# GpSimd makes the convolution's diagonals; buffers of the first head move; three orders change

## The diff under test

GpSimd instead of VectorE makes the diagonals, in 32 pieces of 512 columns instead of 16 of 1024; most pieces wait for a step of VectorE. POOL_INPUT gains (1, 1), (4, 0) and (4, 1). The pool matmuls go block by block. The rotation of the first key block (dve_kr) moves into the norm of the block before. VH, QT and QR move, the store of the latents gets one semaphore per block, and the first head's copies wait for fewer stores.

```diff
-POOL_INPUT = ((1, 0), (3, 2))
+POOL_INPUT = ((1, 0), (1, 1), (3, 2), (4, 0), (4, 1))
...
-        self.VH = [self.view(go + 29696 + i * 4224, (16, 132), BF16) for i in range(2)]
-        self.QT = [self.view(go + 38144 + i * 3072, (T,), BF16) for i in range(2)]
-        self.QR = [self.view(go + 44288 + i * 3072, (T,), BF16) for i in range(4)]
+        self.VH = [self.view(go + o, (16, 132), BF16) for o in (40064, 29696)]
+        self.QT = [self.view(go + 44288 + i * 3072, (T,), BF16) for i in range(2)]
+        self.QR = [self.view(go + o, (T,), BF16) for o in (50432, 53504, 33920, 36992)]
...
+    def pool_taps(self, e, n):
+        i, part = divmod(n, 8)
+        taps = self.VEC[:, CO_CW + 64 * i + 8 * part:CO_CW + 64 * i + 8 * part + 8]
+        o = e.tensor_tensor(out=self.DG[:, i, 512 * part:512 * part + 512].rearrange("p (k c) -> p k c", c=64),
+                            in0=self.IDB.unsqueeze(1).to_broadcast([128, 8, 64]), in1=taps.unsqueeze(2).to_broadcast([128, 8, 64]), op=ALU.mult)
+        if part == 7:
+            o.then_inc(*self.dg_done.up(i))
+
     def pool_mixer(self, e):
+        e.wait_ge(*self.idb_in.at(0))
+        e.wait_ge(*self.vec_in.at(0))
+        e.wait_ge(*self.ln_out.at((0, 1, 7)))
+        n = 0
+        for unit, (i, tb) in enumerate(self.UG):
+            e.wait_ge(*self.cglu.at((i, tb)))
+            for k in range(2):
+                self.pool_taps(e, n + k)
+            n += 2
+            if unit >= 2:
+                e.wait_ge(*self.ln_norm.at((0, 2, self.GATED[unit][-1])))
+                self.pool_taps(e, n)
+                n += 1
+        e.wait_ge(*self.ln_norm.at((0, 2, 7)))
+        while n < 32:
+            self.pool_taps(e, n)
+            n += 1
         e.wait_ge(*self.filled.at(('pw', 3, 2)))
...
-        for slot in (7, 8, 9, 10):
-            e.wait_ge(*self.filled.at(('y', 1, 2 * (slot - 7) + 1, 2)))
-            self.pool_w13(e, 1, slot)
+        for c in range(KC):
+            self.pool_ln_input(e, 1, 1, c)
+            if c % 2:
+                e.wait_ge(*self.filled.at(('y', 1, c, 2)))
+                self.pool_w13(e, 1, 7 + c // 2)
...
-        for gi in range(4):
-            for tb in range(NTB):
+        for tb in range(NTB):
+            for gi in range(4):
                 b, was = self.banks.take(('pw', gi, tb), self.pw_scaled, (gi, tb))
...
-    def dve_taps(self, e, i, part):
-        if i == 0 and part == 0:
-            e.wait_ge(*self.idb_in.at(0))
-            e.wait_ge(*self.ln_out.at((0, 1, 7)))
-        taps = self.VEC[:, CO_CW + 64 * i + 16 * part:CO_CW + 64 * i + 16 * part + 16]
...
-        for i in range(2):
-            for part in range(4):
-                self.dve_taps(e, i, part)
         for i, tb in self.UG_LAST:
             self.dve_cglu(e, i, tb)
-            for part in range(2):
-                self.dve_taps(e, 2 + i // 2, i % 2 * 2 + part)
...
     def pool_mla(self, e):
...
-        e.wait_ge(*self.krb_done.at(2))
+        e.wait_ge(*self.qn_done.at((2, 2)))
         for i in range(4):
             e.dma_start(out=self.QR[i][64:68, 0:1024], in_=self.dr['onehot']).then_inc(*self.onehot_in[i].up(0, 16))
+        e.wait_ge(*self.krb_done.at(2))
...
-        for slot in (7, 8, 9, 10):
-            e.wait_ge(*self.filled.at(('y', 4, 2 * (slot - 7) + 1, 2)))
-            self.pool_w13(e, 3, slot)
+        for tb in range(2):
+            for c in range(KC):
+                self.pool_ln_input(e, 4, tb, c)
+                if tb and c % 2:
+                    e.wait_ge(*self.filled.at(('y', 4, c, 2)))
+                    self.pool_w13(e, 3, 7 + c // 2)
...
+    def dve_kr(self, e, tb):
+        sl = slice(tb * TB, (tb + 1) * TB)
+        a1, a2 = self.TA[0][0:64, :], self.TA[1][0:64, :]
+        e.wait_ge(*self.kr_raw.at(tb))
...
+        e.tensor_tensor(out=a1, in0=self.KRraw[0:64, sl], in1=self.ROC[0:64, sl], op=ALU.mult).then_inc(*self.kr_cos.up(tb))
+        e.wait_ge(*self.filled.at(('krs', tb)))
+        e.tensor_tensor(out=a2, in0=self.ps[self.bank[('krs', tb)]][0:64, :], in1=self.ROS[0:64, sl], op=ALU.mult).then_inc(*self.kr_sin.up(tb))
+        e.wait_ge(*self.kr_sin.at(tb))
+        e.tensor_tensor(out=self.KRb[0:64, sl], in0=a1, in1=a2, op=ALU.add).then_inc(*self.krb_done.up(tb))
+
     def dve_mla_latents(self, e):
         for n in range(9):
             self.dve_ln_part(e, 3, 2, n, self.LATENT)
...
+            if n == 6:
+                self.dve_kr(e, 0)
...
     def act_attend(self, e):
-        self.latents_left(e)
+        e.wait_ge(*self.ckvb_done.at((1, 1)))
+        for tb in range(2):
+            e.wait_ge(*self.ockv_out[tb].at(0))
+        e.wait_ge(*self.qn_done.at((1, 2)))
         for kind, x in self.FIRST:
             self.act_ahead(e, kind, x, 0)
+        self.latents_left(e)
...
     def dve_attend(self, e):
-        self.latents_left(e)
-        for i in range(2):
-            o = e.memset(self.VH[i][:, :, 128:129], 1.0)
-        o.then_inc(*self.vh_ones.up(0))
+        e.wait_ge(*self.qn_done.at((2, 2)))
+        e.wait_ge(*self.krb_done.at(2))
+        e.memset(self.VH[0][:, :, 128:129], 1.0).then_inc(*self.vh_ones.up(0))
         for kind, x in self.FIRST:
             self.dve_ahead(e, kind, x, 0)
             if kind == 'r' and x % 2:
                 self.dve_rotated(e, x, 0)
+        self.latents_left(e)
+        e.memset(self.VH[1][:, :, 128:129], 1.0).then_inc(*self.vh_ones.up(1))
```

More of the change, by code:

```diff
@@ L274, in signals @@
         self.cckv_in, self.ckr_in = s('cckv_in'), s('ckr_in')
-        self.ockv_out, self.okr_out, self.y_out = s('ockv_out'), s('okr_out'), s('y_out')
+        self.okr_out, self.y_out = s('okr_out'), s('y_out')
+        self.ockv_out = [s('ockv_out%d' % tb) for tb in range(NTB)]
         self.filled = s('filled')
@@ L1120, in sp_mla @@
             e.wait_ge(*self.ckvf_done.at((tb, 1)))
-            e.dma_start(out=self.dr['ockvT'][:, sl].rearrange("(c p) t -> p c t", p=128), in_=self.CKVf[:, :, sl]).then_inc(*self.ockv_out.up(tb, 16))
+            e.dma_start(out=self.dr['ockvT'][:, sl].rearrange("(c p) t -> p c t", p=128), in_=self.CKVf[:, :, sl]).then_inc(*self.ockv_out[tb].up(0, 16))
             e.wait_ge(*self.kr_raw.at(tb))
@@ L1240, in dve_ckv_raw @@
         e.tensor_copy(out=self.CKVf[:, c, tb * TB:(tb + 1) * TB], in_=self.ps[self.bank[('lat', tb, 'k', c)]]).then_inc(*self.ckv_raw.up((tb, c)))
+    def dve_kr(self, e, tb):
+        sl = slice(tb * TB, (tb + 1) * TB)
+        a1, a2 = self.TA[0][0:64, :], self.TA[1][0:64, :]
+        e.wait_ge(*self.kr_raw.at(tb))
+        if tb:
+            e.wait_ge(*self.krb_done.at(0))
+        else:
+            e.wait_ge(*self.roc_in.at(0))
+            e.wait_ge(*self.ros_in.at(0))
+        e.tensor_tensor(out=a1, in0=self.KRraw[0:64, sl], in1=self.ROC[0:64, sl], op=ALU.mult).then_inc(*self.kr_cos.up(tb))
[3 more added lines that the diff above has]
+        e.tensor_tensor(out=self.KRb[0:64, sl], in0=a1, in1=a2, op=ALU.add).then_inc(*self.krb_done.up(tb))
     def dve_mla_latents(self, e):
@@ L1256, in dve_mla_latents @@
             e.wait_ge(*self.kr_raw.at(tb))
[L1257 to L1268, removed]
+            if tb == 1:
+                self.dve_kr(e, tb)
             e.wait_ge(*self.rms_rstd.at((tb, 'k')))
@@ L1410, in pe_values @@
             e.wait_ge(*self.o_done.at((h, i // 2 - 1) if i else (h - 1, 5)))
-        if g == 0:
-            e.wait_ge(*self.vh_ones.at(0))
+        if i == 0 and h < 2:
+            e.wait_ge(*self.vh_ones.at(h))
         n_cols = 129 if i < 8 else 128
@@ L1474, in latents_left @@
         e.wait_ge(*self.krb_done.at(2))
-        e.wait_ge(*self.ockv_out.at(2))
+        for tb in range(NTB):
+            e.wait_ge(*self.ockv_out[tb].at(0))
         e.wait_ge(*self.okr_out.at(2))
     def act_attend(self, e):
-        self.latents_left(e)
+        e.wait_ge(*self.ckvb_done.at((1, 1)))
+        for tb in range(2):
+            e.wait_ge(*self.ockv_out[tb].at(0))
+        e.wait_ge(*self.qn_done.at((1, 2)))
         for kind, x in self.FIRST:
             self.act_ahead(e, kind, x, 0)
+        self.latents_left(e)
         for g in range(72):
```

## What the kernel has to compute

```python
# layer 0: ffn -> [conv module | pooling] -> ffn ; layer 1: ffn -> latent attention -> ffn
x = layer_norm(ALPHA * x + w * gate * f(modulate(x, shift, scale)), g, b)
swiglu:  (silu(h @ w1) * (h @ w3)) @ w2
conv:    h = u * sigmoid(gate); h = depthwise_conv(h, 31 taps) + conv_b; silu(layer_norm(h))
pooling: (windowed mean (2, 4, 8, 16) of h - h) @ pool_w[gi], times pool_scale
mixer:   concat(conv, pooling) @ w_out
mla:     q = rms_norm(x @ w_dq) @ w_uq ; ckv, k_rope = x @ w_dkv ; ckv = rms_norm(ckv)
         k, v = ckv @ w_ukv ; rotate q_rope, k_rope ; softmax(q k^T) v, 8 heads, then @ w_o
outputs: y, and the normalised ckv and raw k_rope as the new cache
```

## The kernel as it stood

| what | us |
| --- | --- |
| median of 3 runs | 2035.41 |
| profiled execution | 2036.28 |
| its span, slowest core | 2034.7 |
| span of the other cores | 2023.3 to 2034.3 |
| TensorE busy | 1911.2 (94%) |
| VectorE busy | 883.2 (43%) |
| ScalarE busy | 788.3 (39%) |
| GpSimd busy | 345.9 (17%) |
| GpSimd, one tensor_tensor of 128x512 f32 (two lines), mean | 1.32 and 1.42 |

### Its profile

How to read it: one execution, slowest core, us unless ns; L and a number is a source line. 1 busy time by engine, 2 the same in 40 slices (tenths; PEclk the granted TensorE clock), 3 DMA queues, 4 the chain that set the end, 5 groups by cost and what they waited for, 6 DMA issues and landing times.

```text
span 2034.7 us, 31418 instructions; the slowest of 8 cores (2023.3 to 2034.7 us)
## 1 busy us (share of the span) xinstructions
PE 1911.2 (94%) x11195; PEld 932.0 (46%) x11195; DVE 883.2 (43%) x1357; ACT 788.3 (39%) x1189; POOL 345.9 (17%) x398
## 2 busy tenths in 40 slices
PE   2999999999879999999999999988999889999997
PEld 1444444446434444444444444434555434444446
DVE  1222224678574222246421115755776574212157
ACT  1222113455775111135511114556777485111135
POOL 1111015600110110145000024510000000000244
PEclk9999999999999999999999999988999999999999
DMA  9977764740332846516242220526777741422202
GB/s 179 198 126 106 111 94 74 117 77 2 53 57 50 133 81 111 95 36 94 41 73 50 43 43 1 90 55 118 134 134 138 130 82 28 76 50 43 43 37 89
DMA packets 162549, 167.52 MB, mean 82 GB/s; under 512 B 126360, under 2 KB 128860, under 8 KB 162144
## 3 DMA queue, kind: packets, MB, share of 16 engines
q0 software_dynamic: 31280, 119.22, 36.1%
q1 hardware_dynamic: 131120, 46.30, 10.8%
HBM read 245.83 MB, written 8.26 MB: 125 GB/s over the span
## 4 chain that ended last, share of the span: by engine, by line
PE 79%; DVE 6%; ACT 5%; DMA 5%; issue 4%; SPq 0%; POOL 0%; DVEq 0%; ACTq 0%; POOLq 0%
PE ps L698 43%; PE ps L712 22%; DMA big<-w_ada 3%; ACT big L1493 2%; PE ps L866 1%; PE ps L1468 1%; PE ps L821 1%; PE ps L375 1%; DMA big<-big 1%; DMA big<-xT 1%; PE ps L852 1%; PE ps L518 1%; PE ps L1181 1%; PE ps L1392 1%; PE ps L1393 1%
## 5 line engine op out<-in xcount | busy, mean ns | idle before, releaser
L698 PE MATMUL ps<-big 128*128 128x512 bf16 x4224 | 918.4, 379 | 4.1 <-DMA big<-w 3.2
L698 PEld LDWEIGHTS ps<-big 128*128 128x128 bf16 x4224 | 411.9, 98 | 499.3 <-issue 8.7
L757 DVE TENSOR_TENSOR big<-ps,big 128x512 bf16<-128x512 f32 x264 | 182.6, 692 | 689.5 <-PE ps L698 663.3
L712 PE MATMUL ps<-big 128*128 128x512 bf16 (+1 forms) x2288 | 459.7, 363 | 0.0
L738 ACT ACTIVATE big<-ps 128x512 f32<-128x512 f32 x264 | 157.3, 597 | 678.4 <-PE ps L698 678.4
L712 PEld LDWEIGHTS ps<-big 128*128 128x128 bf16 x2288 | 222.9, 98 | 230.6
L627 DVE SCALAR_TENSOR_TENSOR big<-ps,big 128x512 f32<-128x512 f32 (+1 forms) x152 | 109.5, 721 | 250.2 <-PE ps L712 210.7
L682 POOL DMA_DIRECT2D big<-w x88 | 47.4, 545 | 834.3 <-PE ps L698 301.1
L558 DVE TENSOR_TENSOR big<-big 128x512 f32<-128x512 f32 (+1 forms) x164 | 152.8, 932 | 25.8 <-ACT big L538 9.1
L1542 DVE TENSOR_REDUCE big<-ps 128x1 f32<-128x1536 f32 x64 | 112.4, 1756 | 55.4 <-PE ps L1393 53.4
L492 POOL TENSOR_TENSOR big<-big 128x512 f32<-128x512 f32 (+1 forms) x78 | 103.1, 1321 | 179.6 <-DVE big L627 179.3
(11 more groups left out here) (138 smaller groups left out, 1387.7 us busy)
## 6 DMA issues: line engine op xcount, KB each, us to landing
big<-w POOLq DMA_DIRECT2D x88, 512.0 KB, 7.7
big<-w_ada POOLq DMA_DIRECT2D x72, 512.0 KB, 9.9
big<-w POOLq DMA_DIRECT2D x32, 704.0 KB, 6.7
big<-xT SPq DMA_DIRECT2D x6, 1024.0 KB, 16.7
yT<-big SPq DMA_DIRECT2D x16, 256.0 KB, 2.0
big<-cp_w_in POOLq DMA_DIRECT2D x6, 512.0 KB, 13.9
big<-cp_w_out POOLq DMA_DIRECT2D x4, 512.0 KB, 18.3
big<-w_o POOLq DMA_DIRECT2D x4, 512.0 KB, 11.8
```

What stands on the lines that cost most here:

```text
L698: o = e.matmul(self.ps[b[m]], lhsT=self.WJ[j % NSLOT][:, m, k, :], rhs=self.H[:, k, sl], start=k == 0, stop=k == KC - 1)
L712: o = e.matmul(self.ps[b][:, 0:w], lhsT=self.WC[c][:, j, :], rhs=self.G[:, min(tb, 2), j, t0:t0 + w], start=j == 0, stop=j == NJ - 1)
L757: e.tensor_tensor(out=self.G[:, tb, j, :], in0=self.ps[self.bank[('up', f, j, tb, 1)]], in1=self.TA[self.ta[('up', f, j, tb)]], op=ALU.mul ...
```

## Forecast, written ahead of the run

TensorE, busy for 94% of the span, was taken to bound the kernel. Terms of 3, 5, 5, 1 to 3 and 6 us gave about 21 us, cut to 17 us for other waits: 2018.5 us, range 2010 to 2026.

## Measured

The kernel now needs 0.55% less time.

The changed kernel took 2023.34 us (median of 4 runs, 2021.94 to 2026.36) against 2035.41 us before. The ratio to before is 0.9945, 95% interval 0.9928 to 0.9962: faster by about 12 us, where 17 us were forecast and 2010 to 2026 us was the range. The profiled execution took 2023.13 us; its cores span 2015.0 to 2021.6 us. In some executions of these kernels the cores of one die ran at a lower granted clock and took longer; the times given here are of the others.

What follows compares the result with a forecast made beforehand.

Steps and rivals of the forecast that it cites:

- The modulated inputs: Mixer's output and output projection: GpSimd takes one modulation per chunk from ScalarE; 24 groups times 0.28 us give 6 us.
- a lump of 4 us taken off for other waits: Whole kernel: parts of the sum of about 21 us will meet other waits, so 17 us were forecast.
- The diagonals: Mixer: 16 diagonal steps leave VectorE, pooling ends about 2.5 us earlier, pool matmuls' 3.1 us wait helped; 3 us gain.
- The case for the other side: Mixer: broadcast operands make GpSimd's 1.4 us pieces twice as slow, slow VectorE; diagonals 30 us late, about 2048 us; slower 0.04.
- The key's rotation: Latents: TensorE's 5.2 us wait for the key's rotation goes, as it moves to when VectorE is idle; 5 us gain.
- The first head: Attention's start: with moved buffers ScalarE need not wait 5.21 us for the latents' store before its copies; 5 us gain.
- 1 to 3 us for the clock: The 35 us after the first head's copies: granted clock of 0.71 may rise with fewer gaps; 1 to 3 us gain.

## Afterwards

### Why the prediction was right in its direction and too large in size

The kernel became 12 us faster (2035.41 to 2023.34 us), and 17 us were forecast. The largest part that an experiment ties to an edit is that of the moved buffers: the first head's copies of attention no longer wait for the latents' store. From the first key matmul to the first scores the time fell from 15.46 to 11.05 us, 4.4 us; with the waits put back alone it was 15.66 us, and the kernel took about 2030 us. The modulated inputs on GpSimd come next, with 2.7 us in the blocks where they are written. The whole times do not rank the two: with these inputs put back on ScalarE alone, the kernel took about 2030 us as well.

The median span of the cores fell by 9.9 us, where the forecast's terms add up to 21. That the time lies inside the stated range of 2010 to 2026 us is in part luck: the slowest core's span fell by 13.1 us, 3 us more than the median, of which the forecast said nothing, and a lump of 4 us taken off for other waits stood for two terms that were much too large and one of the wrong sign.

- **The diagonals, 3 us of gain forecast, a loss of 1.3 us measured.** The forecast saw rightly that VectorE kept up with TensorE before, and that the pooling could start only about 2.5 us earlier: from the convolution to the mixer's output matmuls 2.6 us were gained. They did not come where it looked for them, for the pool matmuls' wait of 3.1 us is still 3.0 us; two other waits in the convolution, of 1.65 and 0.91 us, are gone. The step that failed is that taking work from VectorE costs VectorE nothing. While GpSimd multiplies, VectorE's norm steps with both operands in SBUF take up to 1.35 and 1.53 us instead of 0.69. The norm of the last block ends later, and TensorE waits 2.5 us for it. On five of the eight cores the granted clock was then 0.94 of full speed around that wait (446 to 475 us), and their stretch up to the convolution is 67.5 us instead of 63.6; on the three at 1.00 it is 65.9 us. With the diagonals on VectorE again, and everything else changed, the way from the mixer's start to its output matmuls was 109.08 us; with GpSimd it was 110.35 us, 1.3 us longer. On the three cores whose clock did not fall it was 108.7 us, 0.4 us shorter, so the loss hangs on the clock. The 109.08 us are also the time before the change, so the new order of the pool matmuls gained nothing up to there.
- **The case for the other side was half right.** It feared that GpSimd's pieces, with their broadcast operands, would take twice as long and slow VectorE as well. The pieces took 1.27 us each on average and were done before the convolution asked for them; the slower VectorE came, and it was what counted.
- **The key's rotation, 5 us forecast, 0.9 us measured.** The wait of 5.2 us did vanish, but a wait that vanishes is not time won: TensorE ran two matmul groups further and waited 3.6 us for ScalarE's squares, which stood behind raw copies that VectorE makes after the scaling of the block before. The stage fell from 52.27 to 51.39 us only. With those copies moved forward alone it fell to 46.04 us, and the granted clock of the stage, 0.93 to 0.97 in the changed kernel, was 1.00. So the 5 us were there behind one more point of VectorE's order.
- **The first head, 5 us and 1 to 3 us for the clock.** 4.4 us came in its own stage, but not as they were added up. The 5.21 us were ScalarE's wait; TensorE itself waited 2.9 us there. On the two cores that kept a clock of 1.00 before, the stage gained 3.1 us, and the clock of the six others, 0.80 to 0.89, gave the rest when it rose to 1.00. Attention took 2.9 us less (229.37 to 226.43 us). In the trace of before, three of the eight cores ran the first score steps at a lower granted clock and lost some 5.5 us there, and the five others lost near 3 us in the last head; after the change no core lost as much at the start, and none in the last head. With the copies late again attention still took 226.8 us, so that this gain is owed to the earlier start was not shown. With the modulated inputs back on ScalarE, an edit that leaves attention's code alone, it took 228.66 us, so part of the 2.9 us may be scatter; it stays open.
- **The modulated inputs, 6 us forecast, 2.7 us measured.** The mechanism was right, and ScalarE no longer sets the pace in these blocks. What was too large is the product of 24 groups and 0.28 us. Only the last four groups of each of the three blocks ran at the slow pace. And in the third block of the output projection the new pace is 2.28 us and not 2.17, since VectorE's step is at 0.91 us beside GpSimd's and VectorE then has no gap. With the inputs on ScalarE again and all else changed, the blocks were back at their old times: 23.16 us for the mixer's third block (22.12 with GpSimd, 23.07 before) and 43.74 us for the two of the output projection (41.84 and 43.62). The whole kernel lost some 6 us by that, twice what the blocks show; the rest stays open.

The deduction of 4 us for "other waits" was the right thought, but it was a lump; two of the waits could have been read from VectorE's order in the trace of before.

### What to carry to other kernels

Before work is moved from VectorE to GpSimd, look at which VectorE steps will run at the same time: those with both operands in SBUF got slower here, those that read PSUM did not. When a wait is removed, take TensorE's own wait and not that of the engine it waits for, then walk TensorE forward in the old trace to the next thing that it needs and to the instruction that makes it; the gain is the distance to that point, not the length of the old wait. Compare stages, and blocks within them, between their first matmuls: 1.3 us were plain there and lost in the time of the slowest core.

### What the runs showed of the hardware that had not been expected

- A VectorE step of 128x48 bf16, `TENSOR_SCALAR` from SBUF to SBUF, took 14.43 us instead of 0.23 us while GpSimd ran `TENSOR_TENSOR` pieces back to back without waits between them, and ended within 0.05 us of the last piece; on all eight cores it took 14.38 to 14.43 us. It was held up for some 14 pieces of 1.00 us, not for one. The gate products, with one operand in PSUM, took 0.69 us through the same run of pieces. The Trainium skill, page "SBUF — State Buffer", section "Who interferes with whom", says that a VectorE instruction in a two-port mode contends with GpSimd, that `tensor_scalar` can enter such a mode, and that whoever issues second is blocked for the other's whole instruction. Whether this step ran in such a mode no trace shows. Its delay goes further than one instruction: no gap between GpSimd's pieces let VectorE in.
- The cost is mutual: a piece takes 1.00 us where the pieces run behind the norm, and 1.27 us on average where they run between its steps.
- The granted clock can fall around waits of only 2 to 3 us. On the changed kernel it did so at the wait of 2.5 us in the mixer on five cores and not on the three others. At 0.50, a group of eight matmuls that takes 1.89 us at 1.00 took 3.42 us. Of the trace of before (windows: stretch, its length, busy us and instructions of PE, PEld, DVE, ACT and POOL, granted clock, DMA share, GB/s), first the start of attention on core 0, then the last head on core 1, where TensorE waited 2.3 us as the stretch began:

```profile
1378.00:1390.00 12.00, 10.32 (x25) 3.12 (x23) 4.25 (x3) 5.25 (x6) 0.00 (x0) 0.50 0.45 87
```

```profile
1580.00:1590.00 10.00, 8.59 (x53) 5.30 (x54) 5.19 (x5) 3.53 (x3) 0.00 (x0) 0.66 0.76 134
```
